# Convolution inputs as 64 own tokens plus quarter products, attention keys between memory keys and u, history sums in half batches

## What was changed

Four things are changed. The two convolution inputs (ch and cc) are no longer computed for 128 tokens with the kind "one" but with a new kind "conv": the 64 own tokens against 1024 columns as a light unit does, plus four products of the last 32 tokens of the chunk before against 256 columns each, one in each quarter of the partitions of bank 0. ch and cc move from the middle beats to the light ones, between the gates. The keys and values (akv) are computed between the memory keys and u, and the window attention moves ahead of the history sums. The history sums are made in eight half batches, two tiles apart and with two buffers for the transposed table, where they were four batches six tiles apart; the steps behind them get new tile numbers.

The diff, cut to its core ("..." marks what is left out):

```diff
-        self.kind = {"u": "two", "km": "two", "akv": "one", "ch": "one", "cc": "one", "vm": "heads"}.get(name, "own")
+        self.kind = {"u": "two", "km": "two", "akv": "one", "ch": "conv", "cc": "conv", "vm": "heads"}.get(name, "own")
...
-MIDDLE = [("akv", 0), ("ch", 0), ("cc", 0), ("ch", 1), ("cc", 1)]
+MIDDLE = [("akv", 0)]
 LIGHT = [(n, 0) for n in ("mq", "mz", "cb", "cz", "aq", "az", "sz")]
-LIGHT += [(f"gate{MEM}", 0), (f"gate{MEM}", 1), ("vm", 0), (f"gate{CONV}", 0), (f"branch{MEM}", 0), (f"branch{MEM}", 1)]
-LIGHT += [(f"gate{CONV}", 1), (f"gate{ATT}", 0), (f"gate{ATT}", 1), (f"branch{ATT}", 0), (f"branch{ATT}", 1)]
-LIGHT += [(f"branch{CONV}", 0), (f"branch{CONV}", 1), (f"gate{SSM}", 0), ("ga", 0), ("gb", 0), (f"gate{SSM}", 1)]
-LIGHT += [(f"branch{SSM}", 0), (f"branch{SSM}", 1), ("out", 0)]
+LIGHT += [(f"gate{MEM}", 0), (f"gate{MEM}", 1), ("vm", 0), (f"gate{CONV}", 0), (f"gate{CONV}", 1)]
+LIGHT += [(f"branch{MEM}", 0), (f"branch{MEM}", 1), (f"gate{ATT}", 0), ("ch", 0), (f"gate{ATT}", 1), ("cc", 0)]
+LIGHT += [(f"branch{ATT}", 0), (f"branch{ATT}", 1), (f"branch{CONV}", 0), (f"branch{CONV}", 1)]
+LIGHT += [(f"gate{SSM}", 0), ("ga", 0), ("gb", 0), (f"gate{SSM}", 1), (f"branch{SSM}", 0), (f"branch{SSM}", 1), ("out", 0)]
 MERGES = [(b, j) for b in (MEM, ATT, CONV, SSM) for j in range(2)]
 
 FIRST = 24
-HEAVY_BEAT = "hllll"
-MIDDLE_BEAT = "mlmll"
+HIST_PACE = 2
+KM_BEAT = "hllll"
+KV_BEAT = "ml"
+U_BEAT = "hlllll"
...
-    beats = "l" * FIRST + HEAVY_BEAT * len(heavy) + MIDDLE_BEAT * (len(middle) // 2)
+    beats = "l" * FIRST + KM_BEAT * (len(heavy) // 2) + KV_BEAT * len(middle) + U_BEAT * (len(heavy) // 2)
     beats += "l" * (len(light) - beats.count("l"))
     stream = [dict(h=heavy, m=middle, l=light)[b].pop(0) for b in beats]
-    mixed = beats.rindex("m")
+    mixed = max(t for t, (g, i) in enumerate(stream) if g.kind == "conv")
...
-                g.banks = [(2, 3)[turn % 2] if t < mixed else (2, 3, 0)[turn % 3]]
+                g.banks = [(2, 3)[turn % 2] if t < mixed else (2, 3, 0)[turn % 3]] + [0] * (g.kind == "conv")
...
-        v_rows = ry("v_rows", 14, [P, W])
+        v_own = ry("v_own", 14, [P, GC])
+        v_prev = ry("v_prev", 16, [P, W // 4])
+        v_t = ry("v_t", 14, [P, WT, CHUNK + 2])
...
-        tab_t = r3("tab_t", 0, [CHUNK, 8, 2, P])
+        tab_t = r3("tab_t", 0, [CHUNK, 2, 4, 2, P])
...
-        MA_Y = end("vm") + 3
+        MA_Y = max(end("vm") + 3, end("u", 1) + 2)
         AQ_AT = end("aq") + 1
-        U_TR = end("u", 1) + 3
-        HIST_AT = [U_TR + 4 + 6 * b for b in range(4)]
         KV_AT = end("akv") + 2
-        SW_Q = max(HIST_AT[3] + 6, KV_AT + 6)
+        KS_AT = max(KV_AT + 4, PM_AT + WT + 1)
+        SW_Q = KS_AT + 2
         SW_QK = SW_Q + 3
         SW_P = SW_QK + 8
         SW_PV = SW_P + 3
         SW_Y = SW_PV + 4
+        U_TR = max(end("u", 1) + 3, SW_P + 3)
+        HIST_AT = [max(U_TR + 2, SW_Y + 2) + HIST_PACE * b for b in range(8)]
+        HIST_END = HIST_AT[7] + 4
         BU_STEPS = 6
         SCAN_STEPS = 6
-        BU_AT, ROT_AT, SCAN_AT, X_AT, Y_AT = [SW_PV + 3], [], [], [], []
+        BU_AT, ROT_AT, SCAN_AT, X_AT, Y_AT = [HIST_END], [], [], [], []
         for _r in range(2):
             if _r:
-                BU_AT.append(max(ROT_AT[0] + 4, CV_AT + 5))
+                BU_AT.append(ROT_AT[0] + 4)
             ROT_AT.append(max(BU_AT[_r] + BU_STEPS + 1, Y_AT[0] + 3 if _r else 0))
-            SCAN_AT.append(ROT_AT[_r] + 4)
+            SCAN_AT.append(max(ROT_AT[_r] + 4, HIST_END + 12))
             X_AT.append(SCAN_AT[_r] + SCAN_STEPS)
             Y_AT.append(X_AT[_r] + 2 + _r)
-            CV_AT = max(ROT_AT[0] + 4, end("cc", 1) + 4, SW_Y + 3)
-        assert CV_AT + 5 <= Y_AT[0] + 1
+        CV_AT = max(ROT_AT[1] + 4, end("cc") + 3)
+        assert CV_AT + 4 < Y_AT[1] + 6
         GELU_AT = Y_AT[1] + 3
         assert PM_AT + WT + 3 <= start("vm"), (PM_AT, start("vm"))
         assert MA_Y + 2 <= start(f"branch{MEM}") and SW_Y + 3 <= start(f"branch{ATT}")
         assert CV_AT + 6 <= start(f"branch{CONV}")
         assert GELU_AT + 3 <= start("ga"), (GELU_AT, start("ga"))
+        assert end("vm") + 2 <= HIST_AT[0] + 4, (end("vm"), HIST_AT)
...
-                if g.kind == "own":
+                if g.kind in ("own", "conv"):
                     y = stationary.get(g.name, xs)
                     for h in range(HALVES):
                         last = pe.matmul(acc[half[h], g.banks[0], :], y[:, i, :], w[h], start=first,
                                          stop=final and not g.gate)
+                    if g.kind == "conv":
+                        for q in range(4):
+                            last = pe.matmul(acc[32 * q:32 * (q + 1), 0, 0:W // 4], x_own[:, i, CHUNK - 32:CHUNK],
+                                             raw[:, t % RAW, n0 + q * W // 4:n0 + (q + 1) * W // 4], start=first, stop=final)
...
                 for b, at in enumerate(HIST_AT):
-                    if t in (at, at + 1):
-                        pe.wait_ge(*tb_pool.after(f"tab{b}"))
+                    if t == at + 2:
+                        pe.wait_ge(*hs_act.after(f"copy{b}"))
+                        if b:
+                            pe.wait_ge(*hs_act.after(f"sum{b - 1}"))
+                        for i in range(4):
+                            n = 4 * b + i
+                            for c in range(2):
+                                q = ((i % 2) * 2 + c) * HIST * 32
+                                last = pe.matmul(side[:, 2 + i // 2, q:q + HIST * 32], tab_t[:, b % 2, i, c, :],
+                                                 u_rows[:, 0:HIST, 32 * n:32 * n + 32], start=True, stop=True)
+                        hs_pe.inc(last, f"sum{b}")
+                for b, at in enumerate(HIST_AT):
+                    if t == at:
+                        pe.wait_ge(*tb_pool.after(f"tab{b // 2}"))
                         if b == 0:
                             pe.wait_ge(*ut_act.after("copy"))
-                            pe.wait_ge(*pm_columns(4))
-                            pe.wait_ge(*pm_columns(6))
-                            pe.wait_ge(*pm_columns(7))
+                            pe.wait_ge(*sw_dve.after("ysz"))
+                            pe.wait_ge(*sw_act.after("cols"))
                         else:
-                            pe.wait_ge(*hs_act.after(f"sum{b - 1}"))
-                        for i in range(4 * (t - at), 4 * (t - at) + 4):
+                            pe.wait_ge(*hs_act.after(f"copy{b - 1}"))
+                        for i in range(4):
                             for c in range(2):
                                 q = (2 * i + c) * P
-                                last = pe.transpose(side_flat[0:CHUNK, q:q + P], tab[:, b % 2, c, i, :], ident)
-                        if t == at + 1:
-                            hs_pe.inc(last, f"tr{b}")
-                    if t in (at + 3, at + 4):
-                        pe.wait_ge(*hs_act.after(f"copy{b}"))
-                        for i in range(4 * (t - at - 3), 4 * (t - at - 3) + 4):
-                            n = 8 * b + i
-                            for c in range(2):
-                                q = ((i % 2) * 2 + c) * HIST * 32
-                                last = pe.matmul(side[:, i // 2, q:q + HIST * 32], tab_t[:, i, c, :],
-                                                 u_rows[:, 0:HIST, 32 * n:32 * n + 32], start=True, stop=True)
-                        if t == at + 4:
-                            hs_pe.inc(last, f"sum{b}")
+                                last = pe.transpose(side_flat[0:CHUNK, q:q + P], tab[:, b // 2 % 2, c, 4 * (b % 2) + i, :], ident)
+                        hs_pe.inc(last, f"tr{b}")
...
                 if t == SW_Q:
                     pe.wait_ge(*sw_dve.after("qscale"))
                     pe.wait_ge(*sw_dve.after("kscale"))
-                    pe.wait_ge(*hs_act.after("sum3"))
+                    pe.wait_ge(*pm_columns(6))
+                    pe.wait_ge(*pm_columns(7))
                     sw_pe.inc(rows_to_columns(aq[:, :], side[:, 2]), "q")
                     for k in range(KVH):
                         last = pe.transpose(side[:, 3, k * P:(k + 1) * P],
@@ -693,6 +705,8 @@
                 if t == SW_QK:
                     pe.wait_ge(*sw_act.after("qt"))
                     pe.wait_ge(*sw_dve.after("kt"))
+                    pe.wait_ge(*pm_columns(4))
+                    pe.wait_ge(*pm_columns(5))
...
                 if t == SW_Y:
                     pe.wait_ge(*sw_dve.after("ysz"))
-                    pe.wait_ge(*ma_act.after("cols"))
-                    sw_pe.inc(rows_to_columns(aq[:, :], acc[:, Y_BANK]), "y")
+                    sw_pe.inc(rows_to_columns(aq[:, :], side[:, 3]), "y")
                 for r, at in enumerate(BU_AT):
                     if at <= t < at + BU_STEPS:
 
                         pe.wait_ge(*tb_pool.after("b_in"))
                         if r == 0:
```

(99 more changed lines are left out.)

## The computation

```python
D_MODEL, SEQ, CHUNK, BRANCH_W, CONV_W = 2048, 256, 64, 1024, 3

xn = rmsnorm(x, norm_g[l])
memn = rmsnorm(mem, mem_norm_g[l])
(s_u, s_z, c_h, c_b, c_c, c_z, a_q, a_k, a_v, a_z, m_q, m_z) = jnp.split(xn @ w_in[l], split_at, axis=-1)
y_ssm = ssm_branch(s_u, ...) * jax.nn.silu(s_z)
y_conv = conv_branch(c_h, c_b, c_c, conv_w[l]) * jax.nn.silu(c_z)
y_att = swa_branch(a_q, a_k, a_v, ...) * jax.nn.silu(a_z)
y_mem = mem_branch(m_q, memn, w_mem_kv[l], ...) * jax.nn.silu(m_z)
for bi, yb in enumerate((y_ssm, y_conv, y_att, y_mem)):
    gate = jax.nn.sigmoid(xn @ w_merge[l, bi] + b_merge[l, bi])
    merged = merged + gate * (yb @ w_branch[l, bi])
x = x + merged @ w_out[l]

def conv_branch(h, bg, cg, conv_w):
    v = cg * h
    yc = lax.conv_general_dilated(v, conv_w[:, None, :], window_strides=(1,), padding=[(CONV_W - 1, 0)],
                                  dimension_numbers=('NWC', 'WIO', 'NWC'), feature_group_count=BRANCH_W)
    return bg * yc
```

## The kernel as it stood

| what | before |
|---|---|
| time, median of 3 executions | 728.18 us |
| the three executions | 731.71, 728.18, 706.33 us |
| the profiled execution, its own time | 707.9 us |
| its span, slowest core (core 5) | 706.1 us |
| spans of the 8 cores | 699.0 to 706.1 us |
| granted clock of the 8 cores, share of full speed | 0.978 to 0.993 |
| TensorE matmul busy | 609.5 us, 86% |
| VectorE, ScalarE, GpSimd busy | 120.3, 76.5, 150.1 us |
| moved by DMA | 230.57 MB, mean 327 GB/s |

### One profiled run, no edit

How to read it: one execution, slowest core, us unless ns; L and a number is a source line. 1 busy time by engine, 2 the same in 40 slices (tenths; PEclk the granted TensorE clock), 3 DMA queues, 4 the chain that set the end, 5 groups by cost and what they waited for, 6 DMA issues and landing times.

```text
span 706.1 us, 6350 instructions; the slowest of 8 cores (699.0 to 706.1 us)
## 1 busy us (share of the span) xinstructions
PE 609.5 (86%) x2694; PEld 229.7 (33%) x2694; DVE 120.3 (17%) x193; ACT 76.5 (11%) x135; POOL 150.1 (21%) x203
## 2 busy tenths in 40 slices
PE   0876999999999999999999999999988767666675
PEld 0222333233333344434444444333324112111121
DVE  3010322000112000000000001400792651000000
ACT  1030200000200071001130211100000001000000
POOL 4305000001392010600111003960563250000000
PEclk9998999999999999999999999999999999999999
DMA  8999999999999999999998899999999999999994
GB/s 254 343 346 341 334 328 323 344 343 343 345 334 342 346 342 335 267 333 342 345 339 273 283 277 314 349 344 341 350 321 343 343 344 346 330 342 341 340 346 165
DMA packets 33756, 230.57 MB, mean 327 GB/s; under 512 B 3616, under 2 KB 5808, under 8 KB 6208
## 3 DMA queue, kind: packets, MB, share of 16 engines
q1 hardware_dynamic: 31104, 226.86, 94.8%
q10 hardware_dynamic: 2416, 1.71, 1.0%
q0 software_dynamic: 208, 1.60, 0.8%
HBM read 229.10 MB, written 1.05 MB: 326 GB/s over the span
## 4 chain that ended last, share of the span: by engine, by line
PE 54%; DMA 41%; DVE 3%; SPq 1%; issue 1%
DMA raw<-in_stream 38%; PE acc L574 23%; PE acc L552 20%; DMA raw<-in_w_out 3%; PE side L680 2%; PE side L643 2%; PE acc L563 2%; DVE own_w L1217 2%; PE side L671 1%; PE acc L559 1%; PE side L733 1%; DVE ys L1227 0%; DVE own_z L1206 0%; SPq L494 0%; DVE own_w L1206 0%
## 5 line engine op out<-in xcount | busy, mean ns | idle before, releaser
L552 PE MATMUL acc<-raw,xs_prm 128*64 128x512 f32 x960 | 232.8, 613 | 30.5 <-DMA raw<-in_stream 23.8
L552 PEld LDWEIGHTS acc<-raw,xs_prm 128*64 128x64 f32 x960 | 60.6, 138 | 171.0 <-issue 119.6
L574 PE MATMUL acc<-raw,x_own 128*128 128x512 f32 x224 | 111.5, 609 | 0.0
L574 PE MATMUL acc<-raw,m_cols 128*128 128x512 f32 x128 | 61.8, 628 | 10.7 <-DMA raw<-in_stream 10.7
L574 PEld LDWEIGHTS acc<-raw,x_own 128*128 128x128 f32 x224 | 39.3, 189 | 57.2 <-issue 56.7
L574 PEld LDWEIGHTS acc<-raw,m_cols 128*128 128x128 f32 x128 | 24.1, 198 | 47.9 <-issue 43.3
L574 PE MATMUL acc<-raw,x_lo 128*128 128x512 f32 x64 | 34.0, 613 | 1.4 <-DMA raw<-in_stream 1.4
L416 POOL TENSOR_SCALAR stat<-stat 128x2 f32<-128x2 f32 (+2 forms) x5 | 1.0, 196 | 146.4 <-DVE stat L1131 109.5
L1338 POOL TENSOR_TENSOR tab<-decay,cosines 128x512 f32<-128x512 f32 x4 | 5.1, 1268 | 93.1 <-PE side L671 65.3
L1217 DVE TENSOR_TENSOR_SCAN own_w<-ssm_par,own_z 128x64 f32<-128x64 f32 x64 | 24.5, 458 | 0.0
L552 PE MATMUL acc<-raw,y_conv 128*64 128x512 f32 x64 | 15.5, 604 | 9.7 <-DMA raw<-in_stream 9.7
(11 more groups left out here) (275 smaller groups left out, 464.1 us busy)
## 6 DMA issues: line engine op xcount, KB each, us to landing
raw<-in_stream SPq DMA_DIRECT2D x204, 1024.0 KB, 20.2
raw<-in_w_out SPq DMA_DIRECT2D x8, 1024.0 KB, 22.7
mem_rows<-in_mem SPq DMA_DIRECT2D x1, 2048.0 KB, 19.5
x_rest<-in_x_rest_t SPq DMA_DIRECT2D x1, 1536.0 KB, 28.0
bc<-in_ssm_bc POOLq DMA_DIRECT2D x1, 1536.0 KB, 11.0
line_dram<-line ACTq DMA_DIRECT2D x1, 768.0 KB, 31.9
xs_prm<-in_x_own_t SPq DMA_DIRECT2D x1, 600.0 KB, 7.2
bias<-line_dram ACTq DMA_DIRECT2D x2, 256.0 KB, 6.3
```

The costliest lines, as they stand in the source:

```text
L552: last = pe.matmul(acc[half[h], g.banks[0], :], y[:, i, :], w[h], start=first, stop=final and not g.gate)
L574: last = pe.matmul(acc[:, b, :], a, w[k], start=kt == 0, stop=kt == g.kts - 1)
```

## Measured

Run time stayed within half a per cent, down by 0.34%.

| what | before | after |
|---|---|---|
| median of 17 executions each | 708.19 us | 722.45 us |
| ratio of the undisturbed executions | | 0.9966, 95% interval 0.9952 to 0.998 |
| the profiled execution, its own time | 707.9 us | 703.55 us |
| its span on the slowest core | 706.1 us | 701.7 us |
| its span, mean of the 8 cores | 702.8 us | 700.0 us |

The account below looks back on a forecast made before the run. Bound by the weight stream, except where TensorE falls behind: five stretches lose 17 us, 7 us of loss stay, 10 us are won, so the profiled 707.9 us become 698 us, range 689 to 713 us.

Parts of the forecast that it names:

- TensorE had sunk the stream from 360 to 440 us: Stretches from 360 to 440 us: TensorE busy without a break, stream losing 2.1, 3.2, 5.2 and 1.8 us against 345 GB/s.
- the forecast 10 us: Stretches from 280 and from 360 to 440 us: of 17 us lost there together, 10 us are won.
- A convolution unit costs about 1.6 us: Convolution inputs on TensorE: a unit falls from 1.99 to about 1.6 us, removing some 12 us over 32 units.
- The rival, quarter products one behind the other: Convolution units: quarter products do not overlap, 2.7 us a unit, 22 us more TensorE work, about 722 us; slower by over 2% 0.30, 0.12.
- The attention of the keys fits into the stretch of u: Keys' attention moved ahead of the history sums: u beats cost 8.8 us against 9.1 us of data.
- the lag near 280 us stays or grows a little: Stretch from 280 us: the stream at 267 GB/s, losing 4.5 us, was to lag as much or slightly more.
- 7 us of loss stay in these stretches: Stretches from 280 and from 360 to 440 us: 7 us of their 17 us loss were kept.
- Later waits of the convolution and the scans are absorbed by the eight tiles of lead: Convolution and scans: the stream may run eight tiles ahead, so their later waits were to cost nothing.

## Afterwards

### Why the prediction was wrong

The prediction was 698 us with a range of 689 to 713 us, 10 us under the profiled 707.9 us. Measured was a ratio of 0.9966, 2 to 3 us. The direction was right and the gain came where it was forecast, but the size was off by a factor of four: a term of the sum was missing, the wait of the scan's first products.

- *TensorE had sunk the stream from 360 to 440 us, and less work there gives the rate back.* Right. These stretches ran at 308, 289, 256 and 314 GB/s before and run at 340, 345, 337 and 344 now, 11.5 us. That is more than the forecast 10 us. Which of the four parts of the change did it is not shown.
- *A convolution unit costs about 1.6 us with quarter products that overlap at 80 ns apiece.* The number is right, but by luck. Units follow each other at 1.58 us, and 256 quarter instructions took 20.4 us, 80 ns apiece where each lasts 391 ns, so they do overlap. The 80 ns were read from 64 instructions of the scan's output, 5.1 us. These run interleaved with 128 more of the same form, and all 192 together kept TensorE busy for 6.06 us, 32 ns apiece; and each has 64 columns where a quarter product has 256. Two slips, one by 2.5 times and one of four times the width, nearly cancelled. The rival, quarter products one behind the other, is out. The Trainium skill, "TensorEngine Tiling (Array Packing)", Available Configurations and Key Properties, has four independent tiles of 128x32 without row tiling; the rows agree that such instructions overlap.
- *The attention of the keys fits into the stretch of u, and the lag near 280 us stays or grows a little.* Right: that stretch ran at 267 GB/s before and at 285 in the changed kernel's first profile, at 250 and 265 in its profiles from two later sets of executions.
- *7 us of loss stay in these stretches.* Too much: the stretch at 280 us loses 3.5 us now and the four from 360 us 0.8, 4.3 us together.
- *Later waits of the convolution and the scans are absorbed by the eight tiles of lead.* This is the step that failed, and the main cause of the measured outcome. The first products of the scan now stand two tiles behind the last history sum. In between GpSimd must load B and C (12.9 us) and make from B the masked operand of these products (5.7 us). Before, that operand was ready 38 us ahead of its use; now TensorE waits 15.4 us for it. The stream ran on for some 14 us of the wait, with B and C among what it moved, where eight tiles are 24 us of data (8 times 3.04), so part of the lead had been used up before; by which step is not shown. Then it stopped, and from 440 to 500 us it moved 230, 306 and 314 GB/s, a loss of 10.7 us against 345. That is nearly all that had been won.

That this chain is the cause was shown from both sides. With B loaded ahead of the history sums' end and the rest at once behind it, the kernel took 693.6 us on a chip where before took 703.5 us, which is the forecast gain, and on another chip 0.9901 of the kernel before (0.9866 to 0.9937, two executions), against 0.9982 for the change there. With the load made twice it took 713.6 us on the first of these chips: the wait grew by 12.4 us and the time by 10.7 to 12.5 us (the change itself was not run there and is put at 701 to 703 us by its ratios elsewhere).

It is the whole chain and not the first wait alone. With the products put five tiles later the wait for their operand went, but TensorE waited 12.7 us in all for the rotation and the scan's output, which end the same chain, and the kernel took 700.2 us on the chip where before took 703.5. With B loaded early but the rest of the chain as late as in the change, 2.3 us of that wait were left and 15.5 us of waits in all, and the kernel took 0.9947 of before. The theory that the wait for the masked operand alone costs the time fell with that. Nor is it the work of the quarter products: with 19 us of them left out the kernel took 699.9 us on the first of these chips, only 3.6 us under before, and the stream still lost 10.3 us from 440 to 500 us; with all of them made and B loaded early it ran at 333 to 340 GB/s there.

TensorE's clock stood at 0.50 (1.2 GHz) from about 442 to 458 us, having fallen within the wait. The Trainium skill, "TensorE: Matmul & The Clock Gate", Why this matters for your kernels, warns of idle gaps between bursts for this; the rows agree on the fall. What this cost is open in part. With idle products in the wait, which held the clock at 1.00 until about 451 us, the kernel took 0.9984 against 0.9991, a difference inside the intervals; but TensorE was at 0.50 again when it went on, for some 5.5 us and not for 9.5.

### What to carry to other kernels

When steps are packed closer on the bounding engine, go through the waits of each moved step and ask for the longest chain on the other engines between its producer and its consumer: here 18.6 us of load and masks had to fit into two tiles, 3.7 us of TensorE. Do not count on a lead of buffers for such a wait: here eight tiles, 24 us of data, did not hide 15.4 us, as part of the lead was already used and the work behind it (a convolution unit at 1.58 us of TensorE against 1.52 us of data) left no slack to win it back. Moving the consumer later was worth little, as the next consumers hang on the same chain; starting the chain earlier, by giving its first load a place that is free sooner, brought the kernel to the forecast 10 us under before on one chip. And when the cost of one instruction is taken from a group's busy time, look for other groups that run interleaved with it, and compare the widths.

### What the runs showed of the hardware

Instructions of 128x32 that go to different quarters of the partitions overlap: 192 of them with 64 columns kept TensorE busy for 6.06 us, 32 ns apiece where each lasts 219 ns, and 256 with 256 columns for 20.4 us, 80 ns apiece where each lasts 391 ns.

At half clock 8 light instructions took 3.68 us, and 1.94 us behind it. Idle products of 12.3 us in place of most of the wait held TensorE's clock at 1.00 while they ran, and it fell in the 3.9 us that were left. That this shortened the work at half clock by some 4 us and changed the time by no more than the noise was not expected; whether the 5.5 us at half clock that remained cost anything is not shown.

The gain of the same change differed from set to set: 0.9966 (0.9952 to 0.998) over the first executions, 0.9991 (0.998 to 1.0003) and 0.9982 (0.9967 to 0.9997) in two later sets on two chips. The first two intervals only touch, and why is not shown.
